# Attention units of 256 queries, with the weight-value products over 64 keys in pairs

### What is the reference?

```python
def one_block(q_blk):
    s = jnp.einsum('bqkgd,btkd->bkgqt', q_blk, k).astype(jnp.float32) * scale
    p = jax.nn.softmax(s, axis=-1).astype(v.dtype)
    return jnp.einsum('bkgqt,btkd->bqkgd', p, v)
...
attn_x = blocked_attention(qx, k_all, v_all)
mix_x = merge_branches(attn_x, fx, glx, b_gate[layer], w_attn_proj[layer],
                       w_fourier_proj[layer], w_o[layer])
x = x + gt_m * mix_x
x = x + gt_f * swiglu(modulate(rms_norm(x, g_norm_ffn[layer]), sh_f, sc_f),
                      w_gate_up[layer], w_down[layer])
```

### What does the change do?

A unit now has 256 queries, so there are 64 units of 9 steps, and a step covers 256 keys x 256 queries of both heads: the number of steps, their exponentials and the bytes in a score bank stay. `qk` is four matmuls of 256 columns in place of two of 512. `av` splits each product over 128 keys into two over 64 keys, one in each half of TensorE's rows, the form in which `qk` also runs: 16 matmuls in place of 8. The two halves add into a bank each, and no longer a head each, so `read_values` first copies bank 4 to SBUF and adds bank 5 to it, before the reciprocal and the product. The order of `av` steps in the blocks is new, and a unit's turned values fill 256 columns.

```diff
@@ -30,14 +30,15 @@
+
 UB = NKT // 2
 NKP = NKT // 2
-NU = 32
-NB = NU * UB
-NSTEP = 2 * NB
+NU = 64
+NSTEP = NU * UB
+NB = NSTEP // 2
 SEMS = """const scond scbc tabk tabq ac acd modp sq ln rs xn xT hTe hTd mod kps vps ve qps hsq hw hred had hr hrT hrTe
  hrTq kln krs qra qrs fps fe fs ff ch che gx gxe pq pqe pp ppd px pxd ar arh ard
- qk exp av ave rp turn attn m0 m1 m2 m3 t0 t2 d1 d3 mt
+ qk exp av avc avs ave rp turn attn m0 m1 m2 m3 t0 t2 d1 d3 mt
  po eg x1 pg pu sg act pd dg dx drs fin
  d_cond d_ident d_badac d_gcols d_gk d_tabk d_gq d_cs d_alt d_altc d_gfin d_brow d_dft d_wkv d_wf d_wo d_wd""".split()
 RINGS = dict(d_x=10, d_ada=4, d_wq=2, d_tabq=2, d_wm=5, d_x1=8, d_out=4, d_wgu=2)
...
@@ -75,26 +76,32 @@
     return 8 + 4 * ((i % 8) // 4) + i % 4, (i - 16) // 8
-def q_ready(qb, c):
-
+def unit(u):
+
+    qb, i = divmod(u, 16)
+    return qb, 4 * (i // 8) + i % 4, (i % 8) // 4
+
+
+def q_ready(u):
+
+    qb, c, half = unit(u)
     if qb < 2:
-        return 8 * qb + (4 if c < 4 else 8)
-    return 16 + 4 * (qb - 1) + (0 if c < 4 else 8)
+        return 8 * qb + (c // 4) * 4 + 2 * half + 2
+    return 16 + 4 * (qb - 2) + (c // 4) * 8 + 2 * half + 2
+
+
+def last_products(u):
+
+    return (UB * (u + 1) + 1) // 2
 def av_steps(b):
-    u, j = divmod(b, UB)
-    if j == 0:
-        kts = [-3, -2, -1] if u else []
-    elif j == 1:
-        kts = []
-    elif j == 2:
-        kts = [0, 1, 2]
-    else:
-        kts = [2 * j - 3, 2 * j - 2]
-    return [u * NKT + kt for kt in kts]
+    j = b % UB
+    early = {0: (-3, -2, -1), 1: (), 6: ()}.get(j, (-3, -2))
+    other = {1: (-2,), 6: (-3, -2)}.get(j, ())
+    return [[2 * b + k for k in ks if 0 <= 2 * b + k < NSTEP] for ks in (early, other)]
 def plan():
...
@@ -279,8 +286,9 @@
     PT2 = [sb(96 + 4 * i, BF16, (2048,)) for i in range(4)]
     alt = sb(123.5, BF16, (512,), 0, 1)
     GX = sb(124.5, BF16, (4, 128), 0, 1)
-    rr = [sb(127 + i / 16, F32, (8,)) for i in range(2)]
-    att = [sb(121.5 + i, BF16, (512,)) for i in range(2)]
+    avx = [sb(o, F32, (260,)) for o in (120, 125.75)]
+    rr = [sb(127 + i / 16, F32, (4,)) for i in range(2)]
+    att = [sb(122.25 + i / 2, BF16, (256,)) for i in range(2)]
     attnT = [sb(127.5 + 8 * i, BF16, (8, 512)) for i in range(4)]
     FA = sb(159.5, BF16, (4, 4, 512))
     YT = sb(159.5, BF16, (4, 2048))
...
@@ -362,9 +370,9 @@
     def per_head(v):
         return v.unsqueeze(2).to_broadcast([128, 8, 64])
-    def read_pairs():
-
-        return PS[:, 2048:3072].rearrange("p (h x) -> p h x", h=2)[:, :, 0:260].rearrange("p h (t c) -> p h t c", c=65)
+    def by_pair(v):
+
+        return v.rearrange("p (h t c) -> p h t c", h=2, c=65)
     def q_turned(i):
         return (s["hrTe"], NKP + i + 1) if i < 4 else (s["hrTq"], i - 3)
...
@@ -483,39 +491,44 @@
             leave(b, q_turned(i))
         def qk(n):
-            u, kt = divmod(n, NKT)
-            qb, c = divmod(u, 8)
+            u, j = divmod(n, UB)
+            qb, c, half = unit(u)
             p, b0 = c // 4, (n % 2) * 2
-            for i in (3, q_ready(qb, c) - 1):
+            for i in (3, q_ready(u) - 1):
                 w.wait_ge(*q_turned(i))
             if n >= 2:
                 w.wait_ge(s["exp"], n - 1)
             else:
                 take(b0)
                 take(b0 + 1)
-            for hh in range(2):
-                ins = h.matmul(bank(b0 + hh), lhsT=kT[hh * 64:(hh + 1) * 64, p, kt * 128:kt * 128 + 128],
-                               rhs=qT[hh * 64:(hh + 1) * 64, qb, c, :], start=True, stop=True)
+            for a in range(2):
+                for hh in range(2):
+                    ins = h.matmul(bank(b0 + hh)[:, a * 256:a * 256 + 256],
+                                   lhsT=kT[hh * 64:(hh + 1) * 64, p, (2 * j + a) * 128:(2 * j + a) * 128 + 128],
+                                   rhs=qT[hh * 64:(hh + 1) * 64, qb, c, half * 256:half * 256 + 256], start=True, stop=True)
             ins.then_inc(s["qk"], 1)
         def av(n):
-            u, kt = divmod(n, NKT)
-            p = (u % 8) // 4
+            u, j = divmod(n, UB)
+            p = unit(u)[1] // 4
             w.wait_ge(s["exp"], n + 1)
-            w.wait_ge(s["ve"], kt // 2 + 1)
-            if kt == 0:
-                take(4)
-                take(5)
-            for hh in range(2):
-                if kt == 0:
-                    h.matmul(bank(4 + hh)[:, 0:260], lhsT=zeros, rhs=kT[:, 0, 0:260], start=True, stop=False)
-                for t in range(4):
-                    ins = h.matmul(bank(4 + hh)[:, t * 65:t * 65 + 65], lhsT=PT(n)[:, hh * 512 + t * 128:hh * 512 + t * 128 + 128],
-                                   rhs=V[:, kt, 2 * p + hh, 0:65], start=False, stop=kt == NKT - 1 and t == 3)
+            w.wait_ge(s["ve"], j + 1)
+            if j == 0:
+                for r_ in range(2):
+                    take(4 + r_)
+                    rows = slice(r_ * 64, r_ * 64 + 64)
+                    h.matmul(bank(4 + r_)[:, 0:260], lhsT=zeros[rows, :], rhs=kT[rows, 0, 0:260], start=True, stop=False)
+            for a in range(2):
+                for g in range(4):
+                    for r_ in range(2):
+                        rows, c0 = slice(r_ * 64, r_ * 64 + 64), (g // 2) * 512 + a * 256 + (g % 2) * 128
+                        ins = h.matmul(bank(4 + r_)[:, g * 65:g * 65 + 65], lhsT=PT(n)[rows, c0:c0 + 128],
+                                       rhs=V[rows, 2 * j + a, 2 * p + g // 2, 0:65], start=False,
+                                       stop=j == UB - 1 and a == 1 and g == 3)
             ins.then_inc(s["av"], 1)
-            if kt == NKT - 1:
-                for hh in range(2):
-                    leave(4 + hh, (s["ave"], u + 1))
+            if j == UB - 1:
+                leave(4, (s["avc"], u + 1))
+                leave(5, (s["avs"], u + 1))
         def f_mm(i, b, part):
             fg, tb = divmod(i, 4)
...
@@ -612,7 +625,7 @@
         def turn_values(u, b):
             w.wait_ge(s["ave"], u + 1)
             take(b)
-            for t in range(4):
+            for t in range(2):
                 ins = h.transpose(out=bank_bf(b)[:, t * 128:(t + 1) * 128], in_=att[u % 2][:, t * 128:(t + 1) * 128], identity=ident)
             ins.then_inc(s["turn"], 1)
             leave(b, (s["attn"], u + 1))
...
@@ -675,13 +688,16 @@
         for b in range(NB):
             if 2 * b + 2 < NSTEP:
                 qk(2 * b + 2)
-            for n in av_steps(b):
+            early, other = av_steps(b)
+            for n in early:
                 av(n)
             if 2 * b + 3 < NSTEP:
                 qk(2 * b + 3)
+            for n in other:
+                av(n)
             for kind, i, part, nparts, bk in SLOTS[b]:
                 fill(kind, i, part, nparts, bk)
-        for n in av_steps(NB):
+        for n in av_steps(NB)[0]:
             av(n)
         w.wait_ge(s["exp"], NSTEP)
...
@@ -1076,9 +1092,10 @@
         def turned_values(u, b):
             w.wait_ge(s["turn"], u + 1)
-            if u == 16:
+            if u == 32:
                 w.wait_ge(s["m1"], 6)
-            copy(attnT[u // 8][:, u % 8, :], bank_bf(b)[:, 0:512]).then_inc(s["attn"], 1)
+            qb, c, half = unit(u)
+            copy(attnT[qb][:, c, half * 256:half * 256 + 256], bank_bf(b)[:, 0:256]).then_inc(s["attn"], 1)
         def gate_fourier(i, b):
             w.wait_ge(s["m3"], i + 1)
...
@@ -1131,15 +1148,19 @@
                 gate_attention(i, b)
         def read_values(u):
-            sums, pairs = rr[u % 2].rearrange("p (h t) -> p h t", h=2), read_pairs()
-            w.wait_ge(s["av"], NKT * u + NKT)
+            xs, sums = avx[u % 2], rr[u % 2]
+            w.wait_ge(s["av"], UB * u + UB)
             if u >= 2:
                 w.wait_ge(s["ave"], u - 1)
                 w.wait_ge(s["turn"], u - 1)
-            h.reciprocal(out=sums, in_=pairs[:, :, :, 64]).then_inc(s["rp"], 1)
+            copy(xs, bank(4)[:, 0:260]).then_inc(s["avc"], 1)
+            w.wait_ge(s["avc"], u + 1)
+            tt(xs, xs, bank(5)[:, 0:260], ALU.add).then_inc(s["avs"], 1)
+            w.wait_ge(s["avs"], u + 1)
+            h.reciprocal(out=sums.rearrange("p (h t) -> p h t", h=2), in_=by_pair(xs)[:, :, :, 64]).then_inc(s["rp"], 1)
             w.wait_ge(s["rp"], u + 1)
-            tt(att[u % 2].rearrange("p (t h d) -> p h t d", t=4, h=2), pairs[:, :, :, 0:64],
-               sums.unsqueeze(3).to_broadcast([128, 2, 4, 64]), ALU.mult).then_inc(s["ave"], 1)
+            tt(att[u % 2].rearrange("p (t h d) -> p h t d", t=2, h=2), by_pair(xs)[:, :, :, 0:64],
+               sums.rearrange("p (h t) -> p h t", h=2).unsqueeze(3).to_broadcast([128, 2, 2, 64]), ALU.mult).then_inc(s["ave"], 1)
         folds = {END["f", 4 * fg + 3] + 2 + piece: (fg, piece) for fg in range(4) for piece in range(3)}
         tables = {2: 1, END["q", 7] + 10: 2, END["q", 15] + 10: 3}
...
@@ -1158,8 +1179,9 @@
             if b in tables:
                 q_table(tables[b])
```

(23 more changed lines are left out.)

### What did one profiled run look like?

The page is one execution under the profiler, slowest core; times in us unless marked ns, Lnnn a source line. Parts: engine busy times, 40 slices in busy tenths (PEclk is TensorE's granted clock), DMA queues, the critical chain, the costliest instruction groups (busy, mean ns, idle before and its releaser), DMA issues.

```text
span 1418.7 us, 28169 instructions; the slowest of 8 cores (1410.3 to 1418.7 us)
## 1 busy us (share of the span) xinstructions
PE 1303.2 (92%) x10768; PEld 647.7 (46%) x10768; DVE 516.2 (36%) x883; ACT 798.7 (56%) x993; POOL 126.4 (9%) x187
## 2 busy tenths in 40 slices
PE   1466999989899999999999998999999999999997
PEld 1454455544344544544444443544444444444443
DVE  1477355554233343332122122772121122124343
ACT  4264888878788999999999951673111111111111
POOL 1000111120011121110000000220000000000000
PEclk9988999999999999999999999999999999999998
DMA  8963232310413133233243368663416412023231
GB/s 206 235 118 60 44 75 43 59 62 7 79 27 53 27 53 64 44 54 53 53 79 57 72 117 196 154 217 90 89 30 119 74 31 44 16 76 118 104 119 60
DMA packets 24181, 116.45 MB, mean 82 GB/s; under 512 B 3569, under 2 KB 3698, under 8 KB 19954
## 3 DMA queue, kind: packets, MB, share of 16 engines
q0 software_dynamic: 9072, 65.54, 26.3%
q1 hardware_dynamic: 14978, 49.11, 10.6%
HBM read 163.40 MB, written 16.78 MB: 127 GB/s over the span
## 4 chain that ended last, share of the span: by engine, by line
PE 80%; DMA 7%; DVE 6%; issue 3%; ACT 3%; POOL 1%; SPq 0%; DVEq 0%; ACTq 0%; POOLq 0%
PE PS L417 45%; PE PS L497 11%; PE PS L753 11%; PE PS L513 10%; DVE SB L910 4%; DMA SB<-w_kv 3%; DMA SB<-w_mix 2%; ACT SB L869 2%; DMA x_scratch<-SB 1%; DMA SB<-x 1%; DVE SB L921 1%; PE PS L511 1%; PE PS L481 0%; ACT SB L771 0%; PE PS L616 0%
## 5 line engine op out<-in xcount | busy, mean ns | idle before, releaser
L417 PE MATMUL PS<-SB 128*128 128x512 bf16 (+1 forms) x3328 | 753.4, 376 | 30.7 <-DMA SB<-w_mix 10.4
L869 ACT ACTIVATE SB<-PS 128x1024 bf16<-128x1024 f32 x576 | 561.6, 1025 | 85.1 <-PE PS L497 79.8
L417 PEld LDWEIGHTS PS<-SB 128*128 128x128 bf16 x3328 | 306.1, 99 | 395.2 <-issue 102.7
L910 DVE TENSOR_TENSOR SB<-PS,SB 128x512 f32<-128x512 f32 (+3 forms) x294 | 194.2, 676 | 397.4 <-PE PS L417 251.8
L497 PE MATMUL PS<-SB 64*128 64x512 bf16 x1152 | 225.0, 390 | 6.3 <-ACT SB L869 4.1
L513 PE MATMUL PS<-SB 128*128 128x65 bf16 x4608 | 188.6, 194 | 0.4 <-ACT SB L869 0.4
L900 ACT ACTIVATE SB<-PS 128x512 f32<-128x512 f32 x88 | 52.4, 597 | 241.2 <-PE PS L417 237.2
L513 PEld LDWEIGHTS PS<-SB 128*128 128x128 bf16 x4608 | 160.5, 97 | 52.4 <-issue 51.6
L910 DVE TENSOR_TENSOR SB<-SB 128x512 bf16<-128x512 f32 (+4 forms) x211 | 145.5, 698 | 53.9 <-POOL SB L1230 24.9
L753 PE MATMUL PS<-SB 128*128 128x512 bf16 x704 | 152.1, 379 | 1.0 <-DVE SB L910 1.0
L918 DVE SCALAR_TENSOR_TENSOR SB<-SB,PS 128x512 f32<-128x512 f32 x64 | 44.0, 688 | 219.3 <-PE PS L417 219.3
(11 more groups left out here) (66 smaller groups left out, 344.0 us busy)
## 6 DMA issues: line engine op xcount, KB each, us to landing
SB<-w_mix POOLq DMA_DIRECT2D x32, 896.0 KB, 8.5
SB<-x SPq DMA_DIRECT2D x32, 512.0 KB, 8.3
SB<-w_ada POOLq DMA_DIRECT2D x12, 1024.0 KB, 10.0
SB<-w_gu POOLq DMA_DIRECT2D x11, 1024.0 KB, 8.3
x_scratch<-SB SPq DMA_DIRECT2D x16, 512.0 KB, 6.2
SB<-x_scratch SPq DMA_DIRECT2D x16, 512.0 KB, 3.3
out<-SB SPq DMA_DIRECT2D x16, 512.0 KB, 2.6
SB<-w_dn POOLq DMA_DIRECT2D x2, 2048.0 KB, 21.0
```

Source lines behind the costliest of these rows:

```text
L417: ins = h.matmul(out, lhsT=lhs(k), rhs=rhs(k), start=k == 0, stop=k == n - 1 and not more)
L869: h.activation(out=PT(n), in_=bank((n % 2) * 2, 2), func=AF.Exp, scale=1.0).then_inc(s["exp"], 1)
L910: return h.tensor_tensor(out=out, in0=a, in1=b, op=op)
```

### What were the times without the change?

| what | value |
|---|---|
| time, median of 3 runs (range) | 1420.67 us (1419.52 to 1442.86) |
| profiled execution: time of its slowest core (span) | 1418.7 us |
| spans of the 8 cores | 1410.3 to 1418.7 us |
| TensorE matmul busy | 1303.2 us (92%) |
| ScalarE busy | 798.7 us (56%) |
| VectorE busy | 516.2 us (36%) |
| of it `qk` (L497), 1152 matmuls | 225.0 us |
| of it `av` (L513), 4608 matmuls | 188.6 us |
| exponential on ScalarE (L869), 576 instructions | 561.6 us, 1025 ns each |

### What happened to the run time?

The kernel now needs 1.2% more time.

The changed kernel takes 1437.76 us (median of 5 runs) against 1420.67 us for the kernel before: a ratio of 1.0121, 95% interval 1.0101 to 1.0141, or 17 us slower. The profiled execution has a span of 1433.6 us on its slowest core. In some executions of every kernel the cores of one die, or of both, show a lower granted clock and the time is longer; all ratios are made without them.

What follows compares the result with a forecast made beforehand. TensorE was taken to set the pace in the attention. The saving of 58 us, less 10 for ScalarE and 13 for waits, gave 35 us, so 1386 us was predicted, 1360 to 1450 for 8 in 10.

Steps and rivals of the forecast that it cites:

- The drains between the forms: Attention blocks on TensorE: about 0.1 us at each of four form changes; products in row halves spare two.
- The pair of halves at the old pace: Attention products on TensorE: both halves load and run together, so a pair stays at 31 ns.
- The strongest counter-case: TensorE products: 31 ns is an issue limit, adding 143 us, about 1506 us; slower by over 2% had 0.22.
- pairs at 40 ns: TensorE products: a half effect eating 41 us, time left where it was; within 2% had 0.28.
- 0.2 us times 288 blocks = 58 us: Whole attention on TensorE: two form changes spared in each of 288 blocks, 58 us less.
- 10 to 15 us for the smaller units: Accumulator banks, released 64 times instead of 32: waits for VectorE's copy and addition, 10 to 15 us more.
- 10 us for ScalarE's limit: Attention: ScalarE could give back about 11 us in 200 before it is full, taking some 10 us off the saving.

### Why was the prediction wrong?

Two steps of the sum failed. The smaller units, priced at 10 to 15 us of waits for VectorE, cost 22 us with no product in halves and no added work on VectorE at all. And of the 58 us that the halves were to save, 48 after ScalarE's limit, 5 to 8 us showed in the time. The steps one by one:

**The drains between the forms: right.** I had said that products in halves spare two drains of 0.1 us in a block. The undisturbed block went from 2.20 to 2.00 us, 0.10 us less at each of the two places, and a full-form version of the changed kernel was back at 2.21.

**The pair of halves at the old pace: right.** I had expected that the halves load and run together at 31 ns; 8 pairs take 0.24 us, 30 ns each. The strongest counter-case (issue-bound, about 1506 us) didn't come, nor did pairs at 40 ns.

**0.2 us times 288 blocks = 58 us: too large.** Not every block spares both drains. Blocks at the end of a unit have no products between their scores, and 64 units bring twice as many turnings, each a group of its own with its steps into and out of it. On one core the pace of the whole attention (the sum of its groups of matmuls at the time that each kind usually takes) fell from 655.4 to 616.2 us, by 39.

**10 to 15 us for the smaller units: a step that failed.** I priced a wait at each end of a unit by the copy and the addition alone. TensorE's waits for VectorE in the attention rose by 20 us (15.4 to 35.4, mean of the cores), and by the account of one core, which counts the slow stretches around them too, by 29 (15.7 to 44.9). VectorE begins the copy late: on the slowest core between 0.3 and 4.5 us after the unit's last product, and over 1.5 us after it in 18 of 64 units, because norms and evictions stand ahead in its program order. TensorE meanwhile reaches the next unit's banks a block earlier than before, or, with that moved, the turning. With the products and the turning of a unit each begun one block later, the kernel took 1427.96 us (ratio 1.0072 against 1.0121). With the copy and the addition left out as well it took 1423.44 (1.0021). So too little room at the ends of 64 units is worth 7 us, and the added work on VectorE, once there is room, another 7; with the close order kept, leaving that work out gave 4 us, not clear of noise. Putting VectorE's read-out first in each block instead made the kernel 5% slower than the kernel before, because the banks of the other work then went unread.

**A cost that I put at nothing: halts and half clock.** On one core, stretches without a releaser grew from 7.6 to 31.6 us. TensorE halts in the middle of its runs of short products: 4.8 us a core in the changed kernel (halts of over 0.4 us), none in the kernel before. With order and VectorE's work held equal, products in halves took 1423.44 us and the full form 1431.22: of 44 us of pace on one core, 8 reach the end. Halts are 13.6 us a core in halves and 0.3 in the full form, and the longest one looked at was followed by matmuls at half clock. Each of the 90 halts in halves ends 1.2 to 1.65 us after a packet of instructions has landed, so it is most likely for these that TensorE waits: the halves need twice as many product matmuls. Half clock comes behind waits for VectorE as well: from 160 to 830 us it is granted for 8.1 us before and 31.1 after, and the full form in the order of the change, with no such halt, was at half clock for 20 us. This is why the pace is no forecast of the time even where VectorE is given room.

**10 us for ScalarE's limit: about right in size, by luck.** I had said that ScalarE could give back 11 us in 200 before it is full; it was busy for 183.48, which leaves 16.5, and no row led from there to the 10 us. TensorE's waits for ScalarE in the attention rose by 10 us, from 3.8 to 13.7 (mean of the cores), where the full form with the same units and order has 4.7. Most of them (11.6 us) come where two groups of scores follow each other with no products between, and not because ScalarE is full on the whole: from 500 to 700 us it was busy for 173.93 us on the slowest core, less than before.

**The main cause of the measured outcome.** The split into 64 units, with their ends packed closely, costs more than the halves give. The full form with units of 256 and no added work on VectorE is 22 us slower than the kernel before in the order of the change (1442.11 us, ratio 1.0158), and 11 us slower even with room at the ends (1431.22 us, 1.0077). Without room its waits for VectorE are 27.6 us in the attention where they had been 15.4 (mean of the cores), and it is at half clock for 20 us in place of 8; with room they are 19.5 and 8. The halves give 8 us back from there, and their copy and addition take 7. The path from 1420.67 to 1437.76 us by ratios is: units of 256 with room +11, halves -8, copy and addition +7, the close order +7, which makes the 17 us that were measured. Each part holds for its place in this path: in the close order the halves with their copy and addition gain 5 us over the full form, not clear of noise, and in the full form the close order costs 12 us. The units were made smaller for the sake of the halves (two heads, four query tiles and two halves would need four banks), so the change couldn't have the one without the other.

### What carries over to other kernels?

Sparing a drain between forms on a full TensorE is real and can be read off one block, but multiply it by the blocks that have it, and then look at what the new form costs elsewhere: smaller units, an extra addition, a longer program. At each point where a bank is handed over, ask when the reading engine will get to it in its own program order, not how long the reading takes; if there is less than a block of room, moving the first consumer only moves the wait to the next one. Test with the form alone changed, all else equal: it told here that 44 us of pace on a core were 8 us of time.

### What did the runs show of the hardware?

A matmul over 64 rows in each half of TensorE keeps the pace of one over 128 rows, 30 ns a pair with 65 columns, and going from scores to products without a change of form saves 0.10 us each time. TensorE halted for 0.4 to 3.1 us in the middle of a run of small matmuls with no wait in the program, each time until 1.2 to 1.65 us after a packet of the instruction queue had landed (90 halts on eight cores, products in halves with room). Behind the halt of 2.28 us the granted clock was near 0.5 for about 3 us, in which matmuls of 512 columns took 0.46 us each instead of 0.24. Such halts were frequent only in the kernels with 9216 product matmuls (36 to 90 on the eight cores of a kernel, against none to 4 with 4608); the lower clock was not bound to them, it came behind waits for VectorE too (half clock for 8 us of the attention in the kernel before, 31 in the changed one, 20 in its full form, 8 in the full form with room at the ends).
